# A hybrid decoder layer on eight cores: activations feature-major, mixers with the projection weights on chip and laid between the next tile's projections, then ConvFFN over pairs of tiles with the sample rows inside

## The edit

- Activations lie feature-major throughout. The host hands in inputs and weights in the layouts that the kernel reads and turns the outputs back. There are no transposes of normalised rows; the sum of squares over features is a matmul with a block of ones over squares written by ScalarE.
- Mixer part: five stages. All of `w_in` and `w_out` is loaded once and stays on chip in bf16. Stage i holds the input projection of tile i, and between its units of eight matmuls the recurrence, pooling and attention of tile i-1, then that tile's output projection. Stage 4 holds the sample's input projection instead. x1, the residual after the mixers, goes to a DRAM scratch in f32.
- GpSimd writes the normalised input of stages 1 to 3 and the pooling sums. Attention for the prompt takes queries on the partitions, with row maxima, and turns the normalised probabilities by transposes.
- ConvFFN part: tiles 0 and 1 together, then 2 and 3, over 1024 columns. The f32 `w_up` and `w_dn` are read and cast in each of the two passes; the bf16 scratch is gone. The sample's mixers stand between the up blocks of the first pass, and its ConvFFN uses the weights of the second.

```diff
-    wscr = nc.dram_tensor("wscr", [22, 128, 5632], BF16, kind="Internal").ap()
...
-        ring = [sbt(es, "ring%d" % i, [128, 5632], BF16) for i in range(NSLOT)]
...
+    x1scr = nc.dram_tensor("x1scr", [4, 128, 8, 512], F32, kind="Internal").ap()
...
+        Win = sb("Win", 4096, [128, 20, 8, 128], BF16)
+        Wout = sb("Wout", 45056, [128, 8, 8, 128], BF16)
...
+        hT = sb("hT", R3 + 24576, [128, 8, 512], BF16)
...
+        ringU = [sb("ringU%d" % i, 4096 + 4096 * i, [128, 2, 8, 128], BF16) for i in range(6)]
+        ringD = [sb("ringD%d" % i, o, [128, 22, 128], BF16) for i, o in enumerate((28672, 34304, 45056, 50688))]
+        hB = [sb("hB%d" % i, R3 + 16384 + 8192 * i, [128, 8, 512], BF16) for i in range(2)]
+        mT = sb("mT", M0, [128, 22, 1024], BF16)
...
+        X1 = sb("X1", R3 + 101408, [128, 8, 1024])
+        XT = sb("XT", R3 + 134176, [128, 8, 512])
...
-            for t in range(4):
-                pe_in(t)
-                pe_attn_scores(t, 0)
-                pe_pool(t, 0)
-                pe_attn_out(t, 0)
-                pe_pool(t, 1)
-                if t == 3:
-                    for c in range(2):
-                        p = banks.take(pe, ('pp', c), pp_set(c))
-                        pe.e.transpose(out=p[0:15, 0:128], in_=P['u'][:, c, 512:527], identity=ident).then_inc(pp_T.tick(c), 1)
-                for cc in range(4):
-                    pe_katr(t, cc)
-                pe_chunk_scores(t, 0)
-                pe_attn_scores(t, 1)
...
+        def pe_in(i, j):
+            p = ps.take(pe, ('in', i, j), RI, (in_set(i, j),))
+            pe.wait_ge(win_loaded(j))
+            for k in range(8):
+                pe.wait_ge(h_set(i, k))
+                ins = pe.e.matmul(p, lhsT=Win[:, j, k, :], rhs=hT[:, k, :], start=(k == 0), stop=(k == 7))
+            ins.then_inc(in_mm.tick(i, j), 1)
...
+        def pe_out(p_, m):
+            p = ps.take(pe, ('out', p_, m), RI, (x1_set(p_, m),))
+            pe.wait_ge(pool_set(p_, 1), mixh_set(p_, 3, 1), av_set(p_, 1), d_wout[m // 4](m // 4 * 4 + 3))
+            mm8(p, lambda k: Wout[:, m, k, :], lambda k: mixT[:, k, :]).then_inc(out_mm.tick(p_, m), 1)
...
+        def pe_stage(i):
+            p_ = i - 1
+            a, b = 1 <= i <= 4, i <= 3
+            unit = pe_in if b else lambda *_: None
+            if a:
+                pe_ka_sc(p_, 0)
+            unit(i, 6)
+            if a:
+                pe_o_z(p_, 0); pe_ptr(p_, 2)
+            unit(i, 7)
+            if a:
+                pe_ka_sc(p_, 1); pe_ptr(p_, 3)
+            if i == 4:
+                pe_sample_in()
+            unit(i, 8)
+            if a:
+                pe_o_z(p_, 1); pe_pool(p_, 0)
+            unit(i, 9)
+            if a:
+                pe_ka_sc(p_, 2); pe_pv(p_, 0)
+            unit(i, 2)
+            if a:
+                pe_o_z(p_, 2); pe_pool(p_, 1); pe_pv(p_, 1)
+            unit(i, 3)
+            if a:
+                pe_ka_sc(p_, 3)
+            unit(i, 4)
+            if a:
+                pe_o_z(p_, 3)
+            unit(i, 5)
+            for j in range(14, 18):
+                unit(i, j)
+            if i < 3:
+                pe_nsum((i + 1,), sqA, 512, RM, nr_ln(i + 1))
+            if i == 3:
+                pe_nsum(('s',), sqs, 128, RM, nr_ln('s'))
+            if i == 4:
+                pe_nsum(('n2', 0), sqA, 512, RM, nr_ln('n2', 0))
+            unit(i, 18)
+            if a:
+                pe_on(p_, 0)
+            unit(i, 19)
+            unit(i, 0)
+            if a:
+                pe_on(p_, 1)
+            unit(i, 1)
+            if b:
+                pe_scores(i, 0)
+                pe_v(i, 0); pe_v(i, 1)
+                pe_scores(i, 1)
+                pe_v(i, 2)
+                pe_ptr(i, 0)
+                pe_v(i, 3)
+            for m in range(8):
+                if a:
+                    pe_out(p_, m)
+                if b and m == 1:
+                    pe_scores(i, 2)
+                if b and m == 2:
+                    pe_ptr(i, 1)
+                if b and m == 4:
+                    pe_scores(i, 3)
+                if i == 4 and m == 4:
+                    pe_nsum(('n2', 1), sqA, 512, RM, nr_ln('n2', 1))
...
+        def pe_up(q, j):
+            w = ringU[(q * 22 + j) % 6]
+            pa = ps.take(pe, ('a', q, j), RA, (c_id(q, j),))
+            pe.wait_ge(d_wu[(q * 22 + j) % 6](q, j))
+            for t in range(2):
+                for k in range(8):
+                    if j == 0:
+                        pe.wait_ge(hp_set(2 * q + t, k) if q or t else hq_set(0, k))
+                    ins = pe.e.matmul(pa[:, t * 512:(t + 1) * 512], lhsT=w[:, 0, k, :], rhs=hB[t][:, k, :], start=(k == 0), stop=(k == 7))
+            ins.then_inc(a_mm.tick(q, j), 1)
+            if q:
+                p = ps.take(pe, ('as_', j), RXa, (c_id('s', j),))
+                for k in range(8):
+                    pe.wait_ge(hp_set('s', k))
+                    ins = pe.e.matmul(p[:, 0:128], lhsT=w[:, 0, k, :], rhs=hs2[:, k, :], start=(k == 0), stop=(k == 7))
...
+        def pe_down(q, m, pX, pXs):
+            w = ringD[(q * 8 + m) % 4]
+            p = ps.take(pe, ('dn', q, m), RD, (xd_set(q, m),))
+            pe.wait_ge(d_wd[(q * 8 + m) % 4](q, m), m_set(q, 21))
+            for k in range(22):
+                for t in range(2):
+                    ins = pe.e.matmul(p[:, t * 512:(t + 1) * 512], lhsT=w[:, k, :], rhs=mT[:, k, t * 512:(t + 1) * 512], start=(k == 0), stop=(k == 21))
+            ins.then_inc(dn_mm.tick(q, m), 1)
...
+        def pe_downs(q):
+            pX = ps.take(pe, ('ys', q), RX, (y_ln(q),))
+            pXs = ps.take(pe, ('yss',), ((5,),), (y_ln('s'),)) if q else None
+            for m in range(8):
+                pe_down(q, m, pX, pXs)
+                if m:
+                    pe_ysum(q, m - 1, pX, pXs)
+                if q == 0 and m in (2, 4, 6):
+                    pe_nsum(('n2', ('s', 2, 3)[m // 2 - 1]), (sqNs, sqN, sqN)[m // 2 - 1], 128 if m == 2 else 512, ((4,),), nr_ln('n2', ('s', 2, 3)[m // 2 - 1]))
+            pe_ysum(q, 7, pX, pXs)
...
+        STEPS = {5: ['scores'], 6: ['ptr'], 7: ['chunk'], 8: [(0, 0), (0, 1)], 9: [(0, 2), (0, 3)], 10: ['pv', (1, 0)],
+                 11: ['collapse', (1, 1), (1, 2)], 12: [(1, 3), (2, 0)], 13: [(2, 1), (2, 2)], 14: ['o', (2, 3)], 15: ['onorm', (3, 0)],
+                 16: [(3, 1), (3, 2)], 17: [(3, 3)], 19: ['out']}
+        def pe_program():
+            pe_memory()
+            for i in range(5):
+                pe_stage(i)
+            for j in range(22):
+                pe_up(0, j)
+                for step in STEPS.get(j, ()):
+                    pe_sample(step)
+            pe_downs(0)
+            for j in range(22):
+                pe_up(1, j)
+            pe_downs(1)
...
+        def pool_h(i):
+            for k in range(8):
+                pool.wait_ge(nr_set(i))
+                pool.e.tensor_tensor(out=XN[:, k, :], in0=XN[:, k, :], in1=Rn[:], op=ALU.mult).then_inc(xr_set.tick(i, k), 1)
+        def pool_h2(i):
+            for k in range(8):
+                pool.wait_ge(v_mm(i - 1, 3), xr_set(i, k))
+                pool.e.tensor_scalar(out=hT[:, k, :], in0=XN[:, k, :], scalar1=col(LN1 + k), scalar2=None, op0=ALU.mult).then_inc(h_set.tick(i, k), 1)
...
+        def pool_wu(q, j):
+            n = q * 22 + j
+            if n >= 6:
+                pool.wait_ge(b_mm(*divmod(n - 6, 22)))
+                if n - 6 >= 22:
+                    pool.wait_ge(b_mm('s', n - 28))
+            else:
+                pool.wait_ge(v_mm('s', 0))
+            pool.e.dma_start(out=ringU[n % 6][:].rearrange("p a k n -> p (a k n)"), in_=w_up[j]).then_inc(d_wu[n % 6].tick(q, j), 16)
```

More of the change, by code:

```diff
@@ L55, in __init__, with wait_ge @@
         self.e, self.passed = e, {}
[L57 to L64, removed]
-    def __init__(self, tiles, counted):
[L68 to L77, removed]
+    def wait_ge(self, *points):
+        for signal, value in points:
+            if self.passed.get(signal.name, 0) < value:
+                self.passed[signal.name] = value
+                self.e.wait_ge(signal.sem, value)
@@ new lines, with view, take @@
+class Psum:
+    def __init__(self, tiles, counted):
+        self.tiles, self.counted, self.at, self.freed, self.turn = tiles, counted, {}, {}, {}
+    def view(self, group):
+        b = group[0]
+        return self.tiles[b // 2][:, (b % 2) * 512:(b % 2) * 512 + 512 * len(group)]
+    def take(self, pe, event, ring, freed_by):
+        n = self.turn.get(ring, 0)
+        self.turn[ring] = n + 1
+        group = ring[n % len(ring)]
+        for b in group:
+            pe.wait_ge(*self.freed.get(b, ()))
+            self.freed[b] = freed_by
+        self.at[event] = group
+        return self.view(group)
@@ L161, in program @@
[L161 to L175, removed]
@@ new lines, in pe_scores @@
+        def pe_scores(i, s):
+            p = ps.take(pe, ('as', i, s), RS, (mx_set(i, s), ae_set(i, s)))
```

(122 more changed lines are left out.)

2119 lines of the change are left out of this document (1061 added, 1058 removed).

## What the kernel has to compute

```python
def trunk_layer(x, mem_k, mem_v, pool_hist, pos0, S0, conv_hist, lb, ...):
    h = rmsnorm(x, ln1_g)
    proj = h @ w_in                                # 1024 -> 2560
    u, q, fp, i, g, qx = jnp.split(proj, SPLITS, axis=-1)
    o_pool, new_pool = pool_mixer(u, pool_hist, pos0, pool_w, pool_scale)
    o_hgrn, new_S = hgrn2_mixer(q, fp, i, g, S0, lb, onorm_g)   # recurrent state, 4 heads of 128 x 128
    o_x = cross_attn(qx, mem_k, mem_v)             # 4 heads of 64, 256 memory tokens
    x = x + jnp.concatenate([o_pool, o_hgrn, o_x], axis=-1) @ w_out   # 1024 -> 1024
    f_out, new_conv = conv_ffn(x, conv_hist, ln2_g, w_up, conv_w, conv_b, w_down)
    return x + f_out, new_pool, new_S, new_conv

def conv_ffn(x, hist, ln2_g, w_up, conv_w, conv_b, w_down):
    ab = rmsnorm(x, ln2_g) @ w_up                  # 1024 -> 2 * 2816
    a, b = ab[..., :D_FF], ab[..., D_FF:]
    ap = jnp.concatenate([hist.astype(a.dtype), a], axis=1)
    conv = conv_b + sum(conv_w[j] * ap[:, j:j + L] for j in range(3))
    return (jax.nn.gelu(conv) * b) @ w_down, ap[:, -2:]             # 2816 -> 1024
```

## Where the time went without the edit

| | |
|---|---|
| device time, median of 3 (us) | 1321.09 (1310.23 to 1322.21) |
| span of the profiled execution (us), slowest of 8 cores | 1315.1 |
| spans of the other cores (us) | 1298.0 to 1314.7 |
| TensorE matmul busy | 889.8 us (68%), 5823 instructions |
| VectorE / ScalarE / GpSimd busy | 553.6 (42%) / 506.9 (39%) / 91.4 us (7%) |
| mean granted TensorE clock of that core | 0.812 |
| DMA | 192.83 MB, 147 GB/s in the mean |
| chain that ended last, by engine | PE 37%, DVE 19%, DMA 15%, ACT 14%, issue 13% |

### Profiler output for the unedited kernel

How to read it: one execution, slowest core, us unless ns; L and a number is a source line. 1 busy time by engine, 2 the same in 40 slices (tenths; PEclk the granted TensorE clock), 3 DMA queues, 4 the chain that set the end, 5 groups by cost and what they waited for, 6 DMA issues and landing times.

```text
span 1315.1 us, 17475 instructions; the slowest of 8 cores (1298.0 to 1315.1 us)
## 1 busy us (share of the span) xinstructions
PE 889.8 (68%) x5823; PEld 525.4 (40%) x5823; DVE 553.6 (42%) x1088; ACT 506.9 (39%) x883; POOL 91.4 (7%) x141
## 2 busy tenths in 40 slices
PE   2753598768924899697358969934799874224465
PEld 1332243357512344574224438612344563123264
DVE  1135356512263466332635652254356522025554
ACT  3445444332363444334535451455354212140242
POOL 2010112100000000000000000000000001010010
PEclk9786788879955799899669989976799896555688
DMA  9994599999801245247022441730134339981694
GB/s 194 217 195 78 143 156 200 210 210 238 284 33 59 88 146 192 77 148 236 1 96 97 160 176 65 231 122 9 64 129 163 116 105 239 190 111 58 156 316 156
DMA packets 94887, 192.83 MB, mean 147 GB/s; under 512 B 12023, under 2 KB 72070, under 8 KB 80688
## 3 DMA queue, kind: packets, MB, share of 16 engines
q0 software_dynamic: 72064, 130.59, 42.9%
q1 hardware_dynamic: 22736, 61.12, 14.4%
HBM read 184.53 MB, written 39.18 MB: 170 GB/s over the span
## 4 chain that ended last, share of the span: by engine, by line
PE 37%; DVE 19%; DMA 15%; ACT 14%; issue 13%; DVEq 1%; ACTq 1%; POOL 0%; SPq 0%; POOLq 0%
PE ps L399 11%; PE ps L274 8%; PE ps L361 5%; ACT sb_QS L698 4%; DVE sb_QS L974 4%; DVE sb_mT L951 4%; DMA sb_ring<-w_dn 3%; DMA sb_ring<-wscr 3%; PE ps L373 3%; PE ps L377 2%; DMA sb_ring<-w_up 2%; PE ps L281 2%; DMA sb_Vs<-cv 2%; DVE sb_hT L815 2%; DMA sb_ring<-w_in 2%
## 5 line engine op out<-in xcount | busy, mean ns | idle before, releaser
L373 PE MATMUL ps<-sb_hT,sb_ring 128*128 128x512 bf16 (+1 forms) x880 | 191.1, 364 | 18.8 <-DVE sb_hT L815 8.6
L399 PE MATMUL ps<-sb_ring,sb_mT 128*128 128x256 bf16 x1496 | 175.9, 283 | 33.5 <-DVE sb_mT L951 20.5
L377 PE MATMUL ps<-sb_hT,sb_ring 128*128 128x512 bf16 (+1 forms) x880 | 186.9, 358 | 12.3 <-DVE sb_mT L951 12.0
L399 PEld LDWEIGHTS ps<-sb_ring,sb_mT 128*128 128x128 bf16 x1496 | 151.3, 101 | 58.1 <-issue 35.4
L274 PE MATMUL ps<-sb_hT,sb_ring 128*128 128x512 bf16 (+1 forms) x640 | 126.0, 362 | 31.0 <-DMA sb_ring<-wscr 26.1
L695 ACT ACTIVATE sb_TH<-ps 128x512 f32<-128x512 f32 x88 | 52.6, 598 | 200.4 <-DVE sb_TH L970 143.0
L373 PEld LDWEIGHTS ps<-sb_hT,sb_ring 128*128 128x128 bf16 x880 | 83.3, 103 | 107.8 <-issue 30.1
L377 PEld LDWEIGHTS ps<-sb_hT,sb_ring 128*128 128x128 bf16 x880 | 82.8, 102 | 103.2 <-issue 24.0
L1148 POOL DMA_DIRECT2D sb_ring<-wscr x88 | 46.7, 531 | 892.7 <-PE ps L361 293.5
L274 PEld LDWEIGHTS ps<-sb_hT,sb_ring 128*128 128x128 bf16 x640 | 61.9, 105 | 91.1 <-issue 34.2
L974 DVE SCALAR_TENSOR_TENSOR sb_QS<-sb_TH,sb_prm,sb_QS 128x512 f32<-128x512 f32 (+1 forms) x110 | 73.8, 671 | 40.5 <-ACT sb_QS L698 38.3
(11 more groups left out here) (174 smaller groups left out, 985.7 us busy)
## 6 DMA issues: line engine op xcount, KB each, us to landing
sb_ring<-wscr POOLq DMA_DIRECT2D x72, 1024.0 KB, 6.3
sb_ring<-wscr POOLq DMA_DIRECT2D x16, 1408.0 KB, 7.5
wscr<-sb_ring SPq DMA_DIRECT2D x18, 1024.0 KB, 9.5
sb_ring<-w_up POOLq DMA_DIRECT2D x22, 512.0 KB, 22.5
sb_xres<-x_tok SPq DMA_DIRECT2D x17, 512.0 KB, 12.8
y_tok<-sb_xres SPq DMA_DIRECT2D x17, 512.0 KB, 5.3
sb_ring<-w_dn POOLq DMA_DIRECT2D x4, 1408.0 KB, 40.7
wscr<-sb_ring SPq DMA_DIRECT2D x4, 1408.0 KB, 10.4
```

Of the source, the lines that this page charges most:

```text
L373: ins = pe.e.matmul(pa[:, 0:T], lhsT=wv[:, kk, o:o + 128], rhs=hT[:, kk, 0:T], start=(kk == 0), stop=(kk == 7))
L377: ins = pe.e.matmul(pb[:, 0:T], lhsT=wv[:, kk, 256 + o:256 + o + 128], rhs=hT[:, kk, 0:T], start=(kk == 0), stop=(kk == 7))
L399: ins = pe.e.matmul(p[:, 0:256], lhsT=mT[:, kk, s * 128:(s + 1) * 128], rhs=wv[:, kk, :], start=(kk == 0), stop=(kk == 21))
```

## Forecast, written ahead of the run

TensorE was taken as the bound: 759 us of work, plus 55 us start, 10 us memory norm, 60 us mixer waits, 30 us in the ConvFFN and 15 us last norm and store, made 929 us; predicted 930 us, 880 to 1010.

## Measured

The edit saved 11.5% of the run time.

The changed kernel takes 1164.86 us (median of 4 runs, 1164.41 to 1255.45) against 1316.62 us for the kernel before beside it: a ratio of 0.8848, 95% interval 0.88 to 0.8895. It is 11.5% faster. The profiled execution has a span of 1163.7 us.

The account below looks back on a forecast made before the run.

Parts of the forecast that it names:

- The sample is worth 53 us of TensorE, and 30 us in the ConvFFN cover its chain, lower clock and loads: Sample laid into the ConvFFN: about 245 blocks, 53 us; 30 us more for its chain, lower clock and twice-read f32 weights.
- TensorE's work of 759 us at the full clock: Whole kernel: four prompt tiles make 706 us of TensorE and the sample 53 us, at 0.216 us per 512-column matmul.
- 55 us at the start, 10 us for the memory's norm and 60 us of in-order waits in the mixer stages: Additions to TensorE's work: first stage awaiting 18 MB of f32 weights and inputs, the memory's norm chain, waits over mixer stages.
- 4 x 224 blocks of 0.216 us: Projections before the up projection, four tiles: part of 752 blocks a tile, each a 512-column matmul at full clock.
- 4 x 14 us: Mixers and norms of the four prompt tiles: worth about 66 blocks, 14 us of TensorE, in each tile.
- 456 us of blocks (4 x 528): Prompt's ConvFFN over four tiles: its part of the 752 projection blocks a tile, at 0.216 us each.
- 15 us of last norm and store: End of the kernel: 15 us added to TensorE's work for the last norm and store.
- ScalarE and VectorE carry some 45 and 50 us in a stage, so TensorE stays the bound: Each mixer stage: 45 us of ScalarE and 50 us of VectorE, under the stage's 70 to 80 us.
- The strongest way to the other side: Laid-in pieces wait on one another, keeping the clock low: 759 us of work becomes about 1520 us; slower, chance 0.03.

## Looking back

### Why the prediction was wrong

The forecast was faster, at 930 us with a range of 880 to 1010. The direction was right; the time, 1164.9 us, lies 155 us above the range. By the forecast's terms the prompt was to take 847 us and the sample 83; they took 942.8 and 222, where they had taken 1077.7 and 237 before.

The main cause of the measured outcome lies in the prompt: by the profiled spans, of the 151 us gained (1315.1 to 1163.7) the prompt gained 137 (it ended at 1077.7 us before, and the changed kernel without the sample ends at 941.0) and the sample 15 (237 us before, 222 after). The change overlaps each tile's mixers with the next tile's projections, and needs the passage from output projection to up projection once instead of four times. The prompt's mixer part fell from 529 to 412 us, and its ConvFFN from 549 to 529 us. With that overlap undone in three stages (all mixers and the output projection of a tile issued ahead of the next input projection) the kernel took 1217.3 us, 52.4 us more. Of the rest of the 117 us, about 31 us fits with the passages: each had 10.4 us from the last output matmul through square, scale and transposes to the first up matmul (436.3 to 446.65), and three of the four are gone. This part is read from the trace and argued, not tested. Some 33 us are not separated; part of them may be the start, as tile 0 needed 170 us in the kernel before where the others needed 120. The 20 us of the ConvFFN are not separated either.

The forecast was 235 us too low. Of that, 139 us are the sample, 37 us the prompt's mixer part and 58 us the prompt's ConvFFN (rounded). Point by point:

- "The sample is worth 53 us of TensorE, and 30 us in the ConvFFN cover its chain, lower clock and loads": this step failed most. Without the sample the kernel takes 942.8 us, so the sample costs 222 us, where the forecast allowed at most 83. Two waits make up 149 us of it. First, in the second pass over the ConvFFN the sample's b block (the half of the up projection that gelu's output is multiplied with) had one PSUM bank, read late in VectorE's order: 19 waits in 22 columns of the up projection, 3.8 us in the mean, each followed by a block of 5.3 us, in part at the lower clock, in place of 3.6. With the two banks of the sample's blocks taken by turns, for which the b block moved ahead of the prompt's, the kernel took 1055.1 us, 109.8 less. Second, the store of the sample's pooling history in 60-byte pieces stood on the queue ahead of the recurrent state, for which TensorE stood idle for 42 us. With the history stored in whole rows, and nothing else changed, the kernel took 1124.9 us, 40.0 less. With both it took 1016.1 us, and the sample then costs 73 us, inside what the forecast allowed. Both could be seen in the new kernel's text: a ring with one bank whose release stands behind the next column's reading, and a slice of 15 out of 23 as the innermost run of a store.
- Those two waits alone don't bring the time into the range: at 1016.1 us the kernel is still 6 us above it and 86 above the forecast. The terms below are the rest.
- "TensorE's work of 759 us at the full clock": 3% too small. The changed kernel shows 866 us busy; weighted slice by slice (2 us) with the granted clock that is 788 us at full clock. The version with both waits mended shows 828 us busy, 784 at full clock.
- "55 us at the start, 10 us for the memory's norm and 60 us of in-order waits in the mixer stages": the sum came out, but not its terms. TensorE is idle for 128 us before the first up matmul, where these terms make 125. But in the first 62 us, which hold the first tile's input projection but for its values, it is idle for only 23 (the forecast had 65), and after that for 105 (the forecast had 60). That they cancel is luck. A mixer stage took 89 us instead of 77: TensorE is busy for 68, in part at the low clock (0.86 in the mean), and idle for 21.
- Left out of the sum was the lower clock in the mixers. By the forecast's terms the first up matmul should have come at 384 us (4 x 224 blocks of 0.216 us, 4 x 14 us, 9 us of the sample's input projection and the 125 us); it came at 433.5. Up to there TensorE is busy for 306 us where 259 were forecast; weighted with the granted clock as above it is 271, so 12 us are work that was sized too small and 35 us are the lower clock. The largest single wait of the three stages that hold both a tile's mixers and the next tile's projection is for ScalarE's logarithm of the head norms (from 62 to 327 us; total, times, longest):

```profile
PE ps L360 <- ACT Rh L695: 30.6, 3, 11.7
```

- The head norms and the attention scores that wait there take turns on one pair of PSUM banks. ScalarE in its turn is idle for 22.7 us in all until VectorE has read the one buffer (`Rh`) into which that logarithm goes. So this is a ring of the same kind as the sample's; no run took it away.
- The prompt's ConvFFN by the forecast's terms is 456 us of blocks (4 x 528) and 15 us of last norm and store, 471 us. Without the sample it took 528.8 us: busy for 479 (466 at full clock), idle for 50. Of the idle time 21 us lie in the last 31 us of the kernel, and 12.8 us are waits for ScalarE's squares in the first down pass, for the norm of the next two tiles.
- "ScalarE and VectorE carry some 45 and 50 us in a stage, so TensorE stays the bound": the two loads held, 48 and 54 us in 89. That TensorE is then the bound did not: for 21 of the 89 us it waits for them, in order, though neither is full.
- The strongest way to the other side, that TensorE would stay at the lower clock because pieces wait on one another, is what happened in part. It gave a mean clock of 0.80 to 0.89 in the mixer stages and up passes, not 0.5, and cost a part of the gain.

The Trainium skill, "PSUM — Partial Sum Buffer", section "Terms", says that two engines may not be on the same bank and quadrant at once. No run here tried that. The kernels keep to it: a sample block of only 128 columns holds a whole bank, and the version that takes the two banks by turns writes both blocks of a column before either is read.

### What to carry to other kernels

When small work is laid inside a dense loop, look at each PSUM bank it takes: in one iteration, when does its last reader read it, and what stands ahead of that reader in its engine's order? If this is the present iteration's own work, a single bank ties the engines into a ring; here that cost 110 us in 22 columns, and taking the same two banks by turns, with no matmul more or less, took all of it back. Count the pieces of every small store (the innermost contiguous run) before putting it on a queue ahead of a load that someone waits for; here 4096 pieces of 60 bytes cost 40 us. And price laid-in work by leaving it out of the kernel once: it cost 222 us here, hardly less than the 237 it cost alone.

### What the hardware showed that was not expected

- Small pieces were slow beside the casting loads. The load of the same history, also 4096 pieces of 60 bytes, landed in 11.8 us when it was issued at 358 us. The store, issued as the casting loads of weights and keys began, needed 107.2 us: spread evenly that is 256 pieces for each of 16 engines, an estimated 0.42 us a piece. The two differ in direction too, and no run here stored the pieces on quiet engines. The Trainium skill, "DMA: Bandwidth & Descriptors", section "Queues, rings and completion order", says that each DMA engine takes turns between its queues packet by packet. The trace agrees as far as it goes: from 438 to 480 us the small pieces advanced slowly, with 3.4% of the engines' time, while the casting queue took 89%.
- VectorE slows beside GpSimd. The operation kAT (128x512 f32 from two inputs in on-chip memory, L999) took 1.75 us at 65.95 us and at 70.51 us, while GpSimd multiplied XN by Rn (59.9 to 73.4 us), and twice more beside that multiplication in the next two stages; at 82.41 us, beside GpSimd's one-input scaling, it took 0.68 us.

```profile
65.95 1.75 DVE L999 TENSOR_TENSOR kAT<-TH,L 128x512 bf16<-128x512 f32 x1
...
82.41 0.68 DVE L999 TENSOR_TENSOR kAT<-TH,L 128x512 bf16<-128x512 f32 x1
```

- The Trainium skill, "GPSIMD Engine Reference", section "Key points", says that GpSimd shares its interfaces to that memory with VectorE and that VectorE's operations with two inputs there contend. The trace agrees beside GpSimd's two-input multiplication (1.75 us) and shows no such delay beside its one-input scaling (0.68 us).
- After an idle time of 3.7 us in a column of the second up pass the granted clock was 0.54 and then 0.50 for 3.4 us (866.6 to 870.0 us), and the block in them took 5.30 us where the next of the same size took 3.62.
